# First attention: a pair's transposes moved into the next projection tile, with a second probabilities buffer

### What does this kernel compute?

```python
h = rms_norm(x, mix_norm[l])
z = h @ w_in[l]                                   # q, k, v and the three conv inputs
scores = einsum("bnqkgd,bnskd->bnkgqs", qb, k_band) * scale + bias   # 8 heads, blocks of 128 tokens
m = maximum(max(scores), sink)
p = where(mask, exp(scores - m), 0)
probs = p / (sum(p) + exp(sink - m))
attn_out = einsum("bnkgqs,bnskd->bnqkgd", probs, v_band)
conv_out = b_gate * conv3(c_gate * h_conv)
x = x + concatenate([attn_out, conv_out]) @ w_out[l]
```

### What was edited?

On TensorE, `transposes_first(p)` no longer stands behind the scores at the end of an odd tile; it stands between the fourth and the fifth product of the tile after it. On ScalarE, `pt_first(q-1)` moves from ahead of `exp_first(q)` to behind it and behind the weight split of that step. Odd pairs write their probabilities into a new buffer `pr_odd`, even pairs into `Pr`. The values matmuls (`pv_first`) stay where they were, behind the following odd tile.

```diff
+            pr_odd = sb("probs_odd", [P, 2, 3 * BLK], F32, first)
...
+        def first_probs(p):
+            return pr_odd if p % 2 else Pr
...
# ScalarE, exp_first; VectorE, normalise_first; TensorE, transposes_first
-   Pr[:, hh, ...]
+   first_probs(p)[:, hh, ...]
...
# ScalarE, conv
                     if not odd and 2 <= q < QT + 2:
                         out_high(l, q - 2)
-                    if not odd and 1 <= q < QT + 1:
-                        pt_first(l, q - 1)
                     if not odd and q < QT:
                         exp_first(l, q)
                     split_ahead("conv", "wout", l, i)
+                    if not odd and 1 <= q < QT + 1:
+                        pt_first(l, q - 1)
...
# TensorE, conv
-                    tile8(conv_bank(jj, kind), slot)
+                    for k in range(KT):
+                        if k == KT // 2 and i % 2 == 0 and 1 <= i // 2 < QT + 1:
+                            transposes_first(l, i // 2 - 1)
+                        mm = product(conv_bank(jj, kind), slot, k, *hcols(k), k == 0, k == KT - 1)
+                    mm.then_inc(w_used[slot], 1)
...
                     if i % 2 and 2 <= q < QT + 2:
                         pv_first(l, q - 2)
                     if i % 2 and q < QT:
                         scores_first(l, q)
-                    if i % 2 and q < QT + 1:
-                        transposes_first(l, q - 1)
```

More of the change, by code:

```diff
@@ L652, in exp_first @@
                     act.wait_ge(nm_done, l * HEADS + u + 1)
-                    act.activation(Pr[:, hh, 0:BLK], S[:, hh, 0:BLK], ACT.Exp, bias=nm[:, 2 * u:2 * u + 1],
+                    act.activation(first_probs(p)[:, hh, 0:BLK], S[:, hh, 0:BLK], ACT.Exp, bias=nm[:, 2 * u:2 * u + 1],
                                    scale=-1.0, accum_out=sums[:, 2 * u:2 * u + 1])
-                    act.activation(Pr[:, hh, BLK:3 * BLK], S[:, hh, BLK:3 * BLK], ACT.Exp,
+                    act.activation(first_probs(p)[:, hh, BLK:3 * BLK], S[:, hh, BLK:3 * BLK], ACT.Exp,
                                    bias=nm[:, 2 * u + 1:2 * u + 2], scale=-1.0, accum_out=sums[:, 2 * u + 1:2 * u + 2])
@@ L1034, in normalise_first @@
                         at = c + 2 * hh + b
-                        ins = dve.tensor_scalar(Pr[:, hh, cols], Pr[:, hh, cols], rec[:, at:at + 1], None, ALU.mult)
+                        ins = dve.tensor_scalar(first_probs(p)[:, hh, cols], first_probs(p)[:, hh, cols], rec[:, at:at + 1], None, ALU.mult)
                     ins.then_inc(pn_done, 1)
@@ L1512, in transposes_first @@
                     for b in range(3):
-                        tr = pe.transpose(bank[TRANS[hh]][:, b * BLK:(b + 1) * BLK], Pr[:, hh, b * BLK:(b + 1) * BLK], ident)
+                        tr = pe.transpose(bank[TRANS[hh]][:, b * BLK:(b + 1) * BLK], first_probs(p)[:, hh, b * BLK:(b + 1) * BLK], ident)
                     tr.then_inc(tr_done, 1)
```

### What did one profiled run look like?

How to read it: one execution, slowest core, us unless ns; L and a number is a source line. 1 busy time by engine, 2 the same in 40 slices (tenths; PEclk the granted TensorE clock), 3 DMA queues, 4 the chain that set the end, 5 groups by cost and what they waited for, 6 DMA issues and landing times. The chain is left out here.

```text
span 1188.7 us, 26588 instructions
## 1 busy us (share of the span) xinstructions
PE 1178.9 (99%) x10064; PEld 1150.1 (97%) x10064; DVE 815.1 (69%) x1388; ACT 650.2 (55%) x1104; POOL 143.5 (12%) x179
## 2 busy tenths in 40 slices
PE   9999999999999999999999999999999999999999
PEld 9999999899999999999999899999999987999998
DVE  6767664878777665777764878767666766555884
ACT  6545543656555544555543656545545666665662
POOL 2000001462000000000000352000031000001430
PEclk9999999999999999999999999999999999999999
DMA  8766753456666754666753456665753441346652
GB/s 295 217 196 187 259 179 120 149 159 194 194 195 188 255 176 141 195 194 194 244 181 115 156 163 200 187 197 188 254 176 116 149 134 39 110 158 195 187 169 90
DMA packets 59807, 210.83 MB, mean 177 GB/s; under 512 B 7200, under 2 KB 13376, under 8 KB 59616
## 3 DMA queue, kind: packets, MB, share of 16 engines
q1 hardware_dynamic: 59168, 207.65, 54.8%
q0 software_dynamic: 432, 2.29, 0.5%
q10 hardware_dynamic: 144, 0.06, 0.0%
HBM read 208.91 MB, written 1.05 MB: 177 GB/s over the span
## 5 line engine op out<-in xcount | busy, mean ns | idle before, releaser
L1376 PE MATMUL bank<-h_hi,w_hi 128*128 128x256 f32 (+1 forms) x1992 | 562.2, 282 | 0.6 <-DVE w_lo L1121 0.3
L1378 PE MATMUL bank<-h_hi,w_lo 128*128 128x256 f32 (+1 forms) x1992 | 552.5, 277 | 0.0
L1377 PE MATMUL bank<-h_lo,w_hi 128*128 128x256 f32 (+1 forms) x1992 | 552.5, 277 | 0.0
L888 DVE TENSOR_TENSOR w_lo<-w_raw,w_hi 128x1024 fp32r<-128x1024 f32 (+1 forms) x358 | 468.4, 1312 | 76.2 <-ACT w_hi L551 75.6
L551 ACT ACTIVATE w_hi<-w_raw 128x1024 fp32r<-128x1024 f32 (+1 forms) x358 | 395.6, 1109 | 82.4 <-PE bank L1378 68.7
L1376 PEld LDWEIGHTS bank<-h_hi,w_hi 128*128 128x128 f32 x1992 | 374.5, 188 | 4.4 <-issue 2.1
L1377 PEld LDWEIGHTS bank<-h_lo,w_hi 128*128 128x128 f32 x1992 | 374.5, 188 | 1.1
L1378 PEld LDWEIGHTS bank<-h_hi,w_lo 128*128 128x128 f32 x1992 | 374.2, 188 | 0.0
L1376 PE MATMUL bank<-g_hi,w_hi 128*128 128x256 f32 x832 | 230.5, 277 | 1.3 <-DVE mix L1049 0.8
L1378 PE MATMUL bank<-g_hi,w_lo 128*128 128x256 f32 x832 | 230.2, 277 | 0.0
L1377 PE MATMUL bank<-g_lo,w_hi 128*128 128x256 f32 x832 | 230.2, 277 | 0.0
(11 more groups left out here) (197 smaller groups left out, 1155.9 us busy)
## 6 DMA issues: line engine op xcount, KB each, us to landing
w_raw<-in_w SPq DMA_DIRECT2D x296, 512.0 KB, 3.6
w_raw<-in_wd SPq DMA_DIRECT2D x64, 704.0 KB, 4.4
w_raw<-in_relbias SPq DMA_DIRECT2D x64, 64.0 KB, 2.8
btab_sb<-in_btab POOLq DMA_DIRECT2D x1, 1536.0 KB, 10.8
x_res<-in_xT SPq DMA_DIRECT2D x2, 512.0 KB, 6.0
out_T<-x_res SPq DMA_DIRECT2D x8, 128.0 KB, 1.7
rope_sb<-in_rope POOLq DMA_DIRECT2D x1, 272.0 KB, 3.8
mats_sb<-in_mats POOLq DMA_DIRECT2D x1, 192.0 KB, 3.8
```

Source lines behind the costliest of these rows:

```text
L888: dve.tensor_tensor(wlo[:, slot, at:at + cols], raw[:, slot, 0:cols], whi[:, slot, at:at + cols].bitcast(F32), ALU.subtract).then_inc(lo_r ...
L1376: pe.matmul(o, h, xh, start=first, stop=False)
L1377: pe.matmul(o, h, xl, start=False, stop=False)
L1378: return pe.matmul(o, lo, xh, start=False, stop=last)
```

### What were the times without the change?

| what | value |
|---|---|
| median of 3 runs | 1190.38 us (1189.91 to 1191.39) |
| profiled execution, its own time | 1190.52 us |
| profiled execution, span | 1188.7 us |
| TensorE matmul busy | 1178.9 us (99%) |
| VectorE busy | 815.1 us (69%) |
| ScalarE busy | 650.2 us (55%) |
| GpSimd busy | 143.5 us (12%) |

### What was predicted before the run?

TensorE was taken as the bound, busy 99% of the span. Per layer 2.25 + 0.4 - 0.7 gave about +1.9 us, likelier +1.4 us with some hidden; two layers +2.8 us, 1193.2 us, range 1190.2 to 1195.0 us.

### Faster or slower?

The edit hardly moved the run time (+0.37%).

The changed kernel takes 1194.68 us (median of 5 runs, 1194.11 to 1195.51) against 1190.16 us for the kernel before (5 runs): slower by 4.5 us, ratio 1.0037, 95% interval 1.0027 to 1.0048.

A forecast was written before the change was run, and what follows sets the result against it.

The forecast's parts named there:

- the stalls: TensorE, first attention: waits for ScalarE's late copies before the values matmuls of pairs 0, 1 and 2, 2.25 us per layer.
- what the change removes: TensorE, first attention: short waits in front of a pair's transposes disappear, 0.7 us per layer.
- The chain to the copy: ScalarE, first attention: row maxima, exponentials, split, then copies; probabilities ready near 224.3 us (pair 0), 233.0 us (pair 1).
- pair 2 loses about 0.25 us: TensorE, first attention: pair 2's part of the stalls per layer, 0.25 us; pair 3 loses nothing.
- some of it may hide in the short wait ahead of the output projection: TensorE, before the output projection: part of the added time is absorbed, about +1.9 us per layer becoming +1.4 us.
- breaking into a tile: TensorE, first attention: placing transposes inside a tile costs perhaps 0.1 us a pair, 0.4 us per layer.

### Why was the prediction right, and which terms were mis-sized?

The prediction was slower by 2.8 us, 1193.2 us; measured are 4.5 us more, 1194.68 us, inside its range of 1190.2 to 1195.0 us but 0.3 us from the upper end. Its mechanism was right. Its sum came out too small although two of its errors had opposite signs: the stalls were put at 2.25 us a layer and measured 2.99 us, and what the change removes was put too small as well.

- **The main cause is ScalarE's order.** The copy of a pair's transposed probabilities was moved behind the next pair's exponentials and a weight split; the copy of pair 0 ended 5.8 us later (224.22 instead of 218.46 us), while the values matmuls that need it stayed where they were. TensorE waits 1.70, 0.60 and 0.69 us for three copies in the first layer and about the same in the second, 5.9 us in all. With the copy moved and the transposes left in their old place, the kernel took 1195.26 us against 1190.69 us for the kernel before on the same chip: all of the loss. With the transposes moved and the copy left in its old place it took 1190.56 us: none of it.
- **The chain to the copy was read rightly.** The prediction said that the exponentials wait for VectorE's row maxima, which do not depend on the transposes, and so would not come earlier. They ended at 222.4 and 231.1 us before and after. It put the copies' ends near 224.3 and 233.0 us; the values matmuls start at 224.37 and 233.03 us. It had TensorE ready for them at 222.7 and 232.5 us; by its waits it was ready at 222.67 and 232.43 us. (For pair 0 the prediction's own two figures give a stall of 1.6 us, not the 1.5 us that it added up; 1.70 us were measured.) The Trainium skill, "PSUM — Partial Sum Buffer", section "Engine vs sequencer instructions", says that ScalarE's queue is strictly first in, first out. The trace agrees: the transposes of pair 0 were done by about 218.4 us, and the copy began at 223.38 us, behind the work issued ahead of it. With the copy put ahead of the split but still behind the exponentials, the wait of pair 0 fell from 1.70 to 0.75 us.
- **The step that failed in size: "pair 2 loses about 0.25 us".** It lost 0.69 us. The prediction shows no working for this term; its chain has VectorE's row maxima standing where they stood, and those of pair 3 came 0.85 us later. The moved copy also stands ahead of the convolution's high part, which releases VectorE; the first of VectorE's two weight splits then began behind a GpSimd addition instead of ahead of it, and the two took 3.43 us, not 2.89. With that high part put back ahead of the copy, the splits took 2.88 us, pair 2 did not wait, and the conv stage was 0.52 us shorter than in the changed kernel. The Trainium skill, "GPSIMD Engine Reference", section "Specifications", says that GpSimd shares its SBUF interfaces with VectorE, with contention for VectorE instructions that have two SBUF inputs. The split is such an instruction, and the trace agrees: one split took 1.75 us behind the addition and 1.21 us ahead of it.
- **The second mis-sized term: "some of it may hide in the short wait ahead of the output projection".** The prediction took 0.5 us off per layer for this. That wait was 0.38 us before and 0.18 us after in the first layer, so at most 0.2 us hid there. The conv stage grew by 2.16 and 2.13 us, against the prediction's 1.9 us before that discount and 1.4 us after it.
- **What the change removes was judged too small, but is worth nothing here.** The prediction set 0.7 us of removed waits against 0.4 us for breaking into a tile. With the transposes alone moved, and the copy in its old place, the conv stage was 0.54 and 0.58 us shorter than before, so the net is 0.56 us rather than 0.3 us a layer. Taken together, 5.9 us of waits less 1.1 us for this net and 0.4 us of the wait ahead of the output projections leave 4.4 us; the conv stages grew by 4.3 us. Even so the time did not fall: in the output projection TensorE reached the part of its input that comes from the last convolution group before VectorE had made the low part of it, and the two output projections took 46.50 us instead of 45.73 us.

### What carries over to other kernels?

Moving a copy out of PSUM later on an in-order engine moves everything that reads it: ask what that engine does, and what it waits for, between the old and the new place, and when the reader, left where it was, needs the result. Here the copy of pair 0 came to stand behind 2.55 us of waiting for row maxima, 2.2 us of exponentials and 1.0 us of split. It ended 5.8 us later, and its reader, due at 222.67 us, could spare 4.2 us. Work that the moved instruction now stands in front of counts too: a release that came 0.3 us later turned into 0.85 us, because a VectorE split and a GpSimd addition met in the other order.

### What did the runs show of the hardware?

- **A VectorE split and a GpSimd addition that overlap do not share the delay evenly.** The one that begins while the other is running is the one that is stretched most: the split took 1.21 us and the addition 1.73 us when the split began 0.08 us ahead; the split took 1.75 us and the addition 0.90 us when the addition began 0.23 us ahead. Without a split beside it the same addition took 0.74 us, at 222.36 us in the kernel before. The mechanism behind it was not tried apart from these two orders.
- **TensorE's matmuls start at two spacings at the same granted clock of 1.00.** Within a stretch the 128x256 matmuls start either about 0.113 or about 0.118 us apart, and the spacing changes mostly after an interruption. The output projection of the first layer ran at a mean of 0.1178 us in the kernel before and at 0.1135 us after, 23.18 and 22.39 us for the same 192 matmuls. So the profiled execution of the changed kernel got 0.8 us back there by a spacing that the change does not control. In the profiled execution with the copy ahead of the split but behind the exponentials, the matmuls between about 24 and 200 us ran at 0.118 us, where the kernel before had 0.113 us; that accounts for the 6.4 us by which it came late to the conv stage. What selects the spacing stays open.
